# A mixer and expert-retrieval decoder step on one core: three block groups, half-size weight tiles, scores in DRAM, sums over four tokens

**Profiler page.** How to read it: one execution, slowest core, us unless ns; L and a number is a source line. 1 busy time by engine, 2 the same in 40 slices (tenths; PEclk the granted TensorE clock), 3 DMA queues, 4 the chain that set the end, 5 groups by cost and what they waited for, 6 DMA issues and landing times.

```text
span 3776.5 us, 33455 instructions
## 1 busy us (share of the span) xinstructions
PE 2305.5 (61%) x11133; PEld 1181.2 (31%) x11133; DVE 2091.2 (55%) x4808; ACT 432.8 (11%) x1090; POOL 2311.2 (61%) x2213
## 2 busy tenths in 40 slices
PE   6839644179756655687556654886366645555565
PEld 6637344045313321354114321661033311111111
DVE  0164678844554888544448886434378865444201
ACT  4114200014100000122000000230000000000000
POOL 0033332377776777777767777656577777777654
PEclk9869866589877876799778876888678766666788
DMA  9585473499999999999999999979899999999988
GB/s 312 172 288 195 142 266 116 166 392 407 386 365 383 391 350 364 387 406 387 367 376 385 367 365 374 404 292 354 313 379 358 335 341 409 405 410 391 354 308 269
DMA packets 383072, 1267.90 MB, mean 336 GB/s; under 512 B 36619, under 2 KB 45475, under 8 KB 382886
## 3 DMA queue, kind: packets, MB, share of 16 engines
q0 software_dynamic: 304128, 1107.43, 77.5%
q1 hardware_dynamic: 78773, 158.34, 11.8%
HBM read 1251.51 MB, written 14.72 MB: 335 GB/s over the span
## 4 chain that ended last, share of the span: by engine, by line
PE 27%; DMA 20%; DVE 20%; POOL 18%; issue 8%; SPq 3%; DVEq 3%; ACT 1%; POOLq 0%; ACTq 0%
DMA v_ring<-in_v_table_dram,eidt 15%; PE bank L1450 10%; POOL u_ring L647 9%; POOL v_ring L659 8%; DVE u_ring L1128 7%; PE bank L1304 5%; PE bank L1362 3%; DMA u_ring<-in_u_table_dram,eid 3%; SPq L433 3%; PE bank L1288 2%; DVE work L1035 2%; PE bank L1379 2%; DVEq L1041 1%; PE bank L1321 1%; DVE work L1058 1%
## 5 line engine op out<-in xcount | busy, mean ns | idle before, releaser
L1450 PE MATMUL bank<-v_ring,act_x 128*32 128x512 f32 x4224 | 1229.3, 808 | 1031.7 <-DMA v_ring<-in_v_table_dram,eidt 1014.4
L1128 DVE CUSTOM_DVE_ANT_0 u_ring<-u_ring,h 128x1024 f32<-128x1024 f32 x1056 | 1270.0, 1225 | 963.3 <-DMA u_ring<-in_u_table_dram,eid 868.0
L647 POOL DMA_INDIRECT u_ring<-in_u_table_dram,eid x1024 | 1183.5, 1156 | 884.3 <-DVE dot L1128 390.1
L659 POOL DMA_INDIRECT v_ring<-in_v_table_dram,eidt x1056 | 1087.1, 1029 | 551.0 <-PE bank L1450 296.6
L1450 PEld LDWEIGHTS bank<-v_ring,act_x 128*32 128x32 f32 x4224 | 277.7, 135 | 1887.1 <-issue 1860.9
L1379 PEld LDWEIGHTS bank<-hbuf,wring 128*128 128x128 f32 x2240 | 265.3, 200 | 26.3 <-issue 26.3
L1379 PE MATMUL bank<-hbuf,wring 128*128 128x128 f32 x2240 | 270.4, 284 | 2.5 <-ACT hbuf L764 2.5
L1304 PE MATMUL bank<-zc,dring 128*128 128x256 f32 (+1 forms) x1024 | 231.7, 369 | 9.8 <-ACT dring L689 9.8
L1304 PEld LDWEIGHTS bank<-zc,dring 128*128 128x128 f32 x1024 | 184.8, 195 | 49.6 <-issue 29.6
L1288 PE MATMUL bank<-hbuf,wring 128*128 128x256 f32 (+2 forms) x896 | 179.2, 362 | 24.0 <-ACT hbuf L702 17.2
L689 ACT ACTIVATE dring<-ident,cw 128x128 f32<-128x128 f32 x512 | 161.9, 390 | 123.3 <-PE bank L1304 92.7
(11 more groups left out here) (198 smaller groups left out, 1638.3 us busy)
## 6 DMA issues: line engine op xcount, KB each, us to landing
wring<-in_w_query_dram SPq DMA_DIRECT2D x19, 2048.0 KB, 17.8
wring<-in_w_in_dram SPq DMA_DIRECT2D x14, 2048.0 KB, 18.0
wring<-in_w_out_dram SPq DMA_DIRECT2D x9, 2048.0 KB, 19.1
v_ring<-in_v_table_dram,eidt POOLq DMA_INDIRECT x1056, 6.7
wring<-in_w_ada_dram SPq DMA_DIRECT2D x8, 2048.0 KB, 9.6
u_ring<-in_u_table_dram,eid POOLq DMA_INDIRECT x1024, 6.7
xr<-in_x_prompt_dram SPq DMA_DIRECT2D x16, 512.0 KB, 7.9
v_ring<-in_w_ada_dram SPq DMA_DIRECT2D x4, 2048.0 KB, 11.5
```

What stands on the lines that cost most here:

```text
L647: pool.indirect_dma_start(u_ring[:, n % NU], None, u_table[0], bass.IndirectOffsetOnAxis(ap=col, axis=0)).then_inc(u_in[n % NU], 16)
L659: pool.indirect_dma_start(v_ring[:, n % NV], None, v_table[0], bass.IndirectOffsetOnAxis(ap=eidt[:, b % RING, t:t + 1], axis=0)).then_inc( ...
L1128: dve.tensor_tensor_reduce(u_ring[:, n % NU], u_ring[:, n % NU], h2[:, b % 2], 1.0, 0.0, ALU.mult, ALU.add, dot[:, b % 2, k:k + 1]).then_i ...
L1450: last = pe.matmul(acc[h][j * S:(j + 1) * S, :], act_x[:, i % 2, j, a:a + S], v_ring[:, n % NV, h * HALF:(h + 1) * HALF], start=(c == 0), ...
```

**Timings so far.**

- time, median of 3: 3775.31 us
- profiled execution: 3778.68 us, span 3776.5 us
- TensorE / VectorE / GpSimd busy: 2305.5 / 2091.2 / 2311.2 us
- mean granted TensorE clock: 0.786 of 2.4 GHz
- bytes moved: 1267.90 MB, 336 GB/s over the span
- of these gathers (q0) / other transfers (q1): 1107.43 / 158.34 MB
- first gather of u after the start, first of v: about 216 us, 735.2 us
- v gather, issue to landing, 3100 to 3500 us: 6.3 / 6.7 / 9.6 us (min, median, max)

**Computes.**

```python
mod = silu(c) @ w_ada + b_ada                       # 6 modulation vectors
h1 = rmsnorm(x, g_norm1) * (1 + sc1) + sh1
proj = h1 @ w_in + b_in                             # pool | conv value | conv gate
# pool group: trailing means over 2/4/8/16 rows, then w_pool; conv group: GLU,
# causal depthwise conv of width 31, LayerNorm, swish
x = x + gt1 * (concat(pool_out, conv_out) @ w_out + b_out)
h2 = rmsnorm(x, g_norm2) * (1 + sc2) + sh2
q = (h2 @ w_query).reshape(-1, 8, 2, 128)
s = einsum('nhpk,hpmk->nhpm', q, sub_keys)          # 8 heads x 2 x 128 scores
sv, si = top_k(s, 16)                               # then the top 16 of the 256 pair sums
eid, gate = ...                                     # 8 x 16 of 16384 experts per token, softmax
a = einsum('phkd,pd->phk', u_table[eid], h2)
out = einsum('phk,phkd->pd', gelu(a) * gate, v_table[eid])
y = rmsnorm(x + gt2 * out, g_final)
```

**Modification.** The groups of blocks become three instead of five, and the first holds two blocks. A weight tile holds half of the contraction (1 MB instead of 2 MB), so each weight matmul group is done in two halves; ScalarE's queue issues the later tiles instead of SyncE's. Scores of all blocks but the first are copied by ScalarE, stored in DRAM and loaded back shortly before their top-k, whose pieces now have a schedule of their own. The mixer and query steps end at slot 128 (before: slot 222). TensorE waits for four tokens of v and sums them together, and the four places come free at the end of that. The ring of expert numbers and gates has three places instead of five.

```diff
-RING = 5
+RING = 3
...
-GROUPS = [[0], [1, 2], [3, 4], [5, 6], [7, SB]]
+GROUPS = [[0, 1], [2, 3, 4], [5, 6, 7, SB]]
...
-SPAN = [(0, NCH - 1), (0, NCH - 1), (NCH - 1, 3 * NCH - 2), (3 * NCH - 1, 5 * NCH - 2), (5 * NCH - 1, 7 * NCH - 2)]
-MAXP = 2 * P
+PASSES = [[bs[i:i + 2] for i in range(0, len(bs), 2)] for bs in GROUPS]
+SPAN = [None, (0, 46), (48, 4 * NCH)]
+MAXP = 3 * P
...
+HK = KC // 2
+
+def group_tiles(g):
+    out = [("in", g, m, h) for m in range(3) for h in range(2)]
+    out += [("out", g, n, i, h) for n in range(len(PASSES[g])) for i in range(2) for h in range(2)]
+    return out + [("q", g, q, h) for q in range(PARTS) for h in range(2)]
...
-    spread([("top", part, 0, i) for part in range(1, PARTS) for i in range(PIECES)] + [("gap", 2), ("turn", 0)], 0, 17)
     for g in range(1, NG):
-        mixer, queries = mixer_steps(g), query_steps([(part, b) for part in range(PARTS) for b in GROUPS[g]])
...
+        steps = mixer_steps(g) + [("gap", 1)] + query_steps(g)
...
+        spread(steps, *SPAN[g])
+    first = [("exp", 0, 0), ("nrm", 0, 0)] + top_steps([(part, 0) for part in range(1, PARTS)] + [(part, 1) for part in range(PARTS)])
+    spread(first, 0, NCH)
+    for b in range(2, NB):
+        spread(top_steps([(part, b) for part in range(PARTS)]), (b - 1) * NCH + 10, b * NCH + 5)
+    spread(top_steps([(part, SB) for part in range(PARTS)]), LAST * NCH + 5, NB * NCH - 3)
...
+    s_dram = nc.dram_tensor("score_scratch", [NB + 1, PARTS, P, 4 * NKEY], F32, kind="Internal").ap()
...
-        wring = sb("wring", [P, 2, KC, HALF])
+        wring = sb("wring", [P, 2, HK, HALF])
...
+            def spill(part, b):
+                n = SPILL_NO[part, b]
+                sp.wait_ge(s_taken, SCORE_NO[part, b] + 1)
+                sp.dma_start(s_dram[b, part], s_out[:, n % 2].rearrange("p a m -> p (a m)")).then_inc(s_stored[n % 2], 16)
+
+            def scores_load(part, b):
+                i, n = TOP_NO[part, b], SPILL_NO[part, b]
+                sp.wait_ge(s_stored[n % 2], 16 * (n // 2 + 1))
+                if i >= PARTS + 2:
+                    sp.wait_ge(s_used, i - 1)
+                sp.dma_start(s_sb[:, i % 2].rearrange("p a m -> p (a m)"), s_dram[b, part]).then_inc(s_in[i % 2], 16)
...
+            def next_tile(*used):
+                i = tile_after(*used)
+                if i is not None:
+                    act.wait_ge(*tile_used(BEFORE[i]))
+                    act.dma_start(places[PLACE[i]], tile_source(i)).then_inc(w_at[PLACE[i]], 16)
...
-                for j0 in (0, 2):
-                    for j in (j0, j0 + 1):
+                for j in range(4):
+                    n = b * P + 4 * c + j
+                    pe.wait_ge(v_in[n % NV], 16 * (n // NV + 1))
+                for h in range(2):
+                    for j in range(4):
                         n = b * P + 4 * c + j
-                        pe.wait_ge(v_in[n % NV], 16 * (n // NV + 1))
-                    for h in range(2):
-                        for j in (j0, j0 + 1):
-                            n = b * P + 4 * c + j
-                            last = pe.matmul(acc[h][j * S:(j + 1) * S, :], act_x[:, i % 2, j, a:a + S],
-                                             v_ring[:, n % NV, h * HALF:(h + 1) * HALF], start=(c == 0), stop=(c == n_rows - 1))
-                            if h:
-                                last.then_inc(v_free, 1)
+                        last = pe.matmul(acc[h][j * S:(j + 1) * S, :], act_x[:, i % 2, j, a:a + S],
+                                         v_ring[:, n % NV, h * HALF:(h + 1) * HALF], start=(c == 0), stop=(c == n_rows - 1))
+                        if h:
+                            last.then_inc(v_free, 1)
```

More of the change, by code:

```diff
@@ L58 @@
+HEAD = [t for t in group_tiles(0) if t[0] == "in"]
+TAIL = [t for t in group_tiles(0) if t[0] != "in"]
+TILES = [("ada", n, h) for n in range(4) for h in range(2)] + HEAD + [("ada", n, h) for n in range(4, 10) for h in range(2)]
+TILES += TAIL + [("ada", n, h) for n in (10, 11) for h in range(2)]
 FIRST = len(TILES)
 for g_ in range(1, NG):
-    TILES += [("in", g_, m) for m in range(3)] + [("out", g_, h) for h in range(2)] + [("q", g_, q) for q in range(PARTS)]
+    TILES += group_tiles(g_)
 TILE_NO = {t: i for i, t in enumerate(TILES)}
-PLACE = [i % 3 if i < FIRST else (i - FIRST) % 2 for i in range(len(TILES))]
+PLACE = [i % 4 if i < FIRST else (i - FIRST) % 2 for i in range(len(TILES))]
@@ L63 @@
 NTH = [sum(1 for j in range(i) if PLACE[j] == PLACE[i]) for i in range(len(TILES))]
 BEFORE = [max([j for j in range(i) if PLACE[j] == PLACE[i]], default=None) for i in range(len(TILES))]
+OUT_NO = {t: i for i, t in enumerate(t for t in TILES if t[0] == "out")}
+Q_NO = {t: i for i, t in enumerate(t for t in TILES if t[0] == "q")}
 def rows(b):
     return P if b < NB else S
-def query_no(part, b):
-    g = GROUP_OF[b]
-    return PARTS * sum(len(x) for x in GROUPS[:g]) + part * len(GROUPS[g]) + GROUPS[g].index(b)
@@ L77, in query_steps @@
[L77 to L86, removed]
+SCORES = [(part, b) for bs in GROUPS for part in range(PARTS) for b in bs]
@@ new lines, with query_steps @@
+SCORE_NO = {x: i for i, x in enumerate(SCORES)}
+SPILLS = [x for x in SCORES if x[1]]
+SPILL_NO = {x: i for i, x in enumerate(SPILLS)}
+TOPS = [(part, b) for b in range(NB + 1) for part in range(PARTS)]
+TOP_NO = {x: i for i, x in enumerate(TOPS)}
+def query_steps(g):
+    out = []
+    for part in range(PARTS):
+        bs = GROUPS[g]
+        out += [("q", part, b, 0) for b in bs] + [("q", part, bs[0], 1)]
+        for a, b in zip(bs, bs[1:]):
+            out += [("q", part, b, 1), ("s", part, a)]
+        out.append(("s", part, bs[-1]))
+    return out
@@ L89, in mixer_steps, with top_steps @@
+def top_steps(todo):
+    out = []
+    for i, x in enumerate(todo):
+        was = todo[i - 1:i]
+        out += [("top", *x, 0)] + [("exp", *w) for w in was] + [("top", *x, 1), ("top", *x, 2)] + [("nrm", *w) for w in was]
+        out += [("turn", w[1]) for w in was if w[0] == PARTS - 1] + [("top", *x, i) for i in range(3, PIECES)]
+    return out + [("gap", 1), ("exp", *todo[-1]), ("gap", 1), ("nrm", *todo[-1]), ("turn", todo[-1][1])]
 def mixer_steps(g):
@@ L93, in mixer_steps @@
     out = [("state",), ("gap", 1)] if SB in bs else []
-    for b in bs:
-        out += [("xn", b), ("gap", 2), ("x", b)]
+    for i, b in enumerate(bs):
+        out += [("xn", b)] + ([("gap", 2)] if i else []) + [("x", a) for a in bs[i - 1:i]]
+    out += [("gap", 1), ("x", bs[-1])]
     out += [("gap", 2)] if SB in bs else []
-    out += [("in", g, m, c) for m in range(3) for c in range(G)]
-    out += [("conv", g, c, h) for c in range(G) for h in range(2)]
-    out += [("pool", g, c) for c in range(G)]
+    out += [("in", g, m, h, c) for m in range(3) for h in range(2) for c in range(G)]
+    out += [("conv", g, c, i) for c in range(G) for i in range(4)]
+    out += [("pool", g, c, 0) for c in range(G)] + [("pool", g, G - 1, 1)]
     out += [("mean", g), ("gap", 2), ("var", g), ("gap", 1), ("silu", g), ("gap", 1)]
[L101 to L112, removed]
+    for n, bl in enumerate(PASSES[g]):
+        out += [("out", b, n, i, h) for i in range(2) for h in range(2) for b in bl]
+        for b in bl:
+            out += [("gap", 1 if b != SB else 3), ("add", b)]
+        for b in bl:
+            out += [("gap", 1 if b != SB else 5), ("norm", b), ("gap", 3), ("turn2", b)]
+    return out
+COST = {"state": 4, "xn": 3, "x": 2, "mean": 2, "var": 2, "silu": 2, "out": 2.5, "add": 4, "norm": 4, "turn2": 2, "q": 4.5, "s": 1.2,
+        "top": 2.4, "nrm": 0.5, "turn": 0.3, "state_out": 2}
+COST_BLOCK = {"in": 0.9, "conv": 1.9, "pool": 1.4}
 def lay_out():
@@ L131, in spread @@
                 continue
-            if i[0] == "norm" and int(at) % NCH >= NCH - 8:
-                at = float(int(at) + NCH - int(at) % NCH)
             last = int(at)
@@ L240, in build @@
         g2q = xflat[:, 12 * P:14 * P].rearrange("p (n c) -> p n c", n=2)
-        third = v_ring[:, 0:4, :].rearrange("p a (b n) -> p (a b) n", n=HALF)
+        more = [v_ring[:, 2 * i:2 * i + 2, :].rearrange("p a (b n) -> p (a b) n", n=HALF) for i in range(2)]
         ct = y[:, 0:KC * S].rearrange("p (k r) -> p k r", k=KC)
         modst = y[:, KC * S:KC * S + 2 * P].rearrange("p (n c) -> p n c", n=2)
-        places = [wring[:, 0], wring[:, 1], third]
+        places = [wring[:, 0], wring[:, 1]] + more
         krow = v_ring[:, 4:6, :].rearrange("p a (b k) -> p (a b) k", k=P)
@@ L281, in build @@
             sem(n) for n in ("c_in", "par_in", "wp_in", "key_in", "bada_in", "gfin_in"))
-        w_at = [sem(f"w_at{i}") for i in range(3)]
+        w_at = [sem(f"w_at{i}") for i in range(4)]
         xr_in = [sem(f"xr_in{i}") for i in range(2)]
@@ L290, in build @@
         h2_stored = [sem(f"h2_stored{i}") for i in range(2)]
+        s_stored = [sem(f"s_stored{i}") for i in range(2)]
+        s_in = [sem(f"s_in{i}") for i in range(2)]
```

(214 more changed lines are left out.)

243 lines of the change are left out of this document (129 added, 114 removed).

**After the run.** The kernel now needs 5.3% more time.

The changed kernel takes 3980.39 us (3963.58 to 3988.97) against 3775.69 us in the runs beside it: a ratio of 1.0532, 95% interval 1.0510 to 1.0554. It is slower by 205 us, and its profiled execution has a span of 3969.6 us against 3776.5 us. The windows of the kernel after (stretch, length, busy us of each engine, clock, DMA share, GB/s) stand beside the earlier trace rows; the last one lies in the end, where only v flows.

The account below looks back on a forecast made before the run. The flow of gathered table rows was taken as the bound: 3775 + 65 (start) - 140 (to first v) - 40 (bytes) + 55 (tail) + 25 (middle) = 3740 us, range 3620 to 3880.

Parts of the forecast that it names:

- The price of the late return of places: Summing four tokens at once returns v's ring places later: 55 us more in the tail, 25 us more in the middle.
- 8.5 us per four tokens: Tail, a chunk: 5.7 us landing, 2 of TensorE, 0.8 issue; 8.5 us instead of 6.8, 32 times, 55 us more.
- nearly ten us of GpSimd's issues: Middle: nearly ten us of issue cover the chain of landing and sum most of the time; 25 us added.
- The strongest way to a slower kernel: Rival: TensorE stays at its lower clock, sum about 3.8 us, 12 us a chunk: about 3880 us; slower overall 0.37.
- The start: Before u's gathers: second block's query matmuls, wider convolution and projection, output pass, norm; about 75 us, 65 counted.
- the time from there to the first v: 216 to 735 us before: 24 of 66 top-k pieces leave (57 us); with finer steps 140 us less in all.
- the finer steps: Stretch up to the first v: beyond 57 us from top-k pieces leaving, they bring the estimated saving to 140 us.
- The bytes: Middle: 28 MB of weights go, 14 MB of scores come, 14.7 million bytes net; about 40 us less at 380 GB/s.
- 115 had been counted: Terms without the sum over four: 65 us more at the start, 140 us less to first v, 40 us less in the middle.

**Why the prediction was wrong.**

The forecast was 3740 us, a gain of 35 us, with a range of 3620 to 3880 us; the measured time is 3980.39 us, a ratio of 1.0532 (1.0510 to 1.0554).

The main cause is the sum over four tokens with a ring of six places. Put back to pairs alone, the changed kernel takes 3698.72 us (0.9783 of before); put alone into the kernel before, the sum over four makes 4045.84 us (1.0686). GpSimd's wait for TensorE shows it: 297 us before, 570 us after, 296 us with pairs restored, 571 us with the sum over four alone. Six places hold three pairs but only one and a half sums of four, so after each sum two gathers have to be issued and landed before the next can start. Two places more, from the fifth block on, bring 3980 to 3758.72 us with the sum as it is.

In what follows the middle is the time from the first gather of v to the last gather of u for the eight blocks, and the tail is what comes after it.

- **The price of the late return of places was set at 55 us in the tail and 25 us in the middle, 80 us; this is the step that failed.** Measured by spans it is 270 us: 122 us in the tail (452.0 against 330.5 with pairs) and 149 us in the middle (2773.5 against 2624.6). The mechanism was named, the size was not.
- In the tail the forecast reckoned 8.5 us per four tokens instead of 6.8, with a sum of 2 us, for 32 sums. Where only v flows it took 10.0 us, with a sum of 3.4 us, and the tail has 41 sums (164 gathers of v start after the last u). With seven idle matmuls behind each sum, which held most sums of the tail at 1.93 us, it was 400.9 us, 70 us above pairs: 1.7 us for each of 41, as reckoned. The other 51 us are the price of the slow sum. The clock was read from the kernel before, where TensorE worked 99 of 150 us in the tail at 0.87 of 2.4 GHz; in the changed kernel it worked 63 of 200 us at 0.67. The Trainium skill says in "TensorE: Matmul & The Clock Gate", Part 1, that the throttled state is the default and activity releases it; the rows agree: after some 3 us of idling a sum took 3.4 us, after 0.7 us it took 1.93 us.
- In the middle the forecast held that nearly ten us of GpSimd's issues would cover landing and sum. Once the mixer and query steps are over (from about 2300 us on), the median landing is 6.3 us and a sum takes 3.4 to 3.7 us: together ten, with nothing left for the wait for the last of four arrivals or for TensorE's other steps. When GpSimd stands for v, its later u stand too, since it issues in order: from 2700 to 3100 us it issued 272 gathers instead of 301 with pairs (366 against 400 GB/s). With the idle matmuls, at a clock of 0.94, it issued 287, and with eight places and the slow sum 305: the slow sum is a part of it, and two more places take it all away.
- The strongest way to a slower kernel was put at 3880 us: the lower clock, and 12 us per four tokens of v while u and v both flow. That turn came: 272 gathers in 400 us are eight in 11.8 us. The time was 100 us short of the measured one. The clock is a part of the loss: with the idle matmuls from the fifth block on the changed kernel takes 3879.76 us. It is not the whole, since with eight places the clock is still 0.60, and nearly all of that loss is gone where they act (a tail of 339.7 us, 330.5 with pairs).
- The start was expected 65 us longer, and the time from there to the first v 140 us shorter. In the changed kernel with pairs the first u comes 86 us later (289.4 against 203.7; the 216 us given for the kernel before is its seventh gather of u) and the first v 452 us after it instead of 532, 79 us less. So both terms were off, and instead of 75 us nothing was gained by the first v (741.6 against 735.2). Why the finer steps gave so little there stays open.
- The bytes were right: 1253.62 MB instead of 1267.90, 14.3 less. With pairs the middle is 83 us shorter than before; 40 us had been expected. The earlier end of the mixer and the finer steps may be in that; no run separates them. In all, the rest of the change gained 80 us of span (3696.7 against 3776.5), where 115 had been counted.

So without the sum over four the change would have gained 2.2%, and the sum over four, which saves TensorE time where TensorE is not the limit, cost more than three times as much as that.

**What to carry to other kernels.**

When a consumer takes its ring's places in larger batches, count the ring in batches: six places are three pairs, but one and a half fours, and every turn then pays issue, landing and sum one after the other. Give the ring room for two whole batches, or leave the batch small; time saved on an engine that waits for data bought nothing here, and its clock fell (0.87 to 0.67 in the tail). Price a chain at the clock that it will have once the engine idles, not at the one in the profile before.

**What the runs showed of the hardware that was not expected.**

A sum of four takes 1.93 us with seven idle matmuls behind each sum, at a granted clock of 0.99 (3650 to 3850 us), the same as a sum of two in the changed kernel with pairs (1.91 us, at 0.96):

```profile
3511.15 1.91 PE L1585 MATMUL bank<-v_ring,act_x 128*32 128x512 f32 x8 [1.92 <-DMA v_ring<-in_v_table_dram,eidt]
```

Four weight blocks of 32 columns ran side by side, twice the work in the same time. The Trainium skill, "TensorEngine Tiling (Array Packing)", Theoretical Speedup, gives up to four times for a dimension of 32 or less; the step from two to four that these rows show agrees with it.

The mean granted clock of a stretch need not be that of the instructions that matter: with four idle matmuls behind each sum it stood at 0.85 (3650 to 3850 us), and most sums still took 3.3 us; seven were needed to bring them to 1.93 us.
